# Top-k in an encoder step: a bit search for each row's k-th score and a count of ties in place of eight maxima at a time, and all indexer work moved into the projection stage

## What was changed

The search keeps one 32-bit threshold per row. For each bit from the top down, one VectorE pass over the row's scores (`is_ge`, with the sum along the row as a second output) counts the scores at or above the threshold, and two operations on a few columns set or clear the bit. After 32 bits the threshold is the k-th score. `choose` then makes the mask in six passes, a running sum among them, which lets in as many keys equal to the threshold, in order, as are still wanted. The scores of all seven ranks are made in `block_c_in` (16 items more there, none in the mixer) and kept side by side, ranks 3 to 6 over the place of the indexer queries; the weight ring of that stage has four slots instead of five. The mixer no longer turns the indexer keys. Ranks 0 to 2 are searched for 18 bits in `block_c_in` (three passes beside each tile of the last two chunks), for 12 more ahead of the mixer's first head, and for the last two in its first six heads; the passes of ranks 3 to 6 (128) lie in heads 18 to 65, and their masks are made in heads 66 to 77. In a step the search now comes behind the head's own operation.

```diff
-def rounds(m):
-
-    return (TOPK if C_RANKED[m] < SAMPLE else TOPK_SAMPLE) // 8
-
-
-ROUND_TILES = 7
-ROUNDS_BEFORE = 2 * ROUND_TILES
-ROUNDS_AHEAD = 5
-RING = 3
-IDX_WIDTH = [max(nkeys(t) for t in C_RANKED[n::RING]) for n in range(RING)]
+def chosen(m):
+
+    return TOPK if C_RANKED[m] < SAMPLE else TOPK_SAMPLE
+
+
+
+FIRST_RANKS, LAST_RANKS = range(0, 3), range(3, len(C_RANKED))
+BITS = 32
...
+        idx = [top.take(f"idx_scores{m}", [P, w]) for m, w in zip(FIRST_RANKS, first_widths)]
+        NR = len(C_RANKED)
+        edge, miss = [top.take(n, [P, NR], I32) for n in ("search_edge", "search_miss")]
+        counts, spare = [top.take(n, [P, NR]) for n in ("search_counts", "search_spare")]
+        seen = top.take("search_seen", [P, 2, SEQ], U8, 1)
+        over_qi, at = qi[:].rearrange("p t c -> p (t c)"), 0
+        scored = [x[0:rows(t)] for x, t in zip(idx, C_RANKED)]
+        for m in LAST_RANKS:
+            n = nkeys(C_RANKED[m])
+            scored.append(over_qi[:, at:at + n])
+            at += n
+        searched = (scored, edge, miss, counts, spare, seen)
...
-    def find(self, dve, ranks):
-
-        for m in ranks:
-            if m in self.last:
-                dve.wait_ge(self.chain, self.last[m])
-            self.step(m, dve.max(self.eight(m), self.scored(m)))
-
-    def mark(self, dve, ranks):
-
-        for m in ranks:
-            dve.wait_ge(self.chain, self.last[m])
-            self.step(m, dve.match_replace(self.scored(m), self.eight(m), self.scored(m), TAKEN))
-
-    def take(self, dve, ranks):
-
-        self.find(dve, ranks)
-        self.mark(dve, ranks)
-
-    def close(self, dve, m):
-
-        dve.wait_ge(self.chain, self.last[m])
-        self.step(m, dve.tensor_scalar(self.scored(m), self.scored(m), TAKEN, MASKED, ALU.not_equal, ALU.mult))
+                dve.memset(out[0:CHUNK, nk - CHUNK:nk], BARRED).then_inc(self.barred, 1)
+
+    def wait_scores(self, eng, ranks):
+        eng.wait_ge(self.mixed, IDX_HEADS * ranks.stop)
+        eng.wait_ge(self.barred, sum(C_RANKED[m] < SAMPLE for m in range(ranks.stop)))
...
+class Search:
+
...
+    def __init__(self, nc, c, tag, searched):
+        self.scored, self.edge, self.miss, self.counts, self.spare, self.seen = searched
+        self.chain = c(nc.semaphore(tag + "search_steps"))
+        self.steps = 0
...
+    def unit(self, dve, ranks, u):
+
+        n = len(ranks)
+        step, m = u // n, ranks[u % n]
+        r, nk = rows(C_RANKED[m]), nkeys(C_RANKED[m])
+        if u % n == 0:
+            self.settle(dve)
+        else:
+            dve.wait_ge(self.chain, self.steps - 1)
+        self.step(dve.tensor_scalar(self.seen[0:r, u % n % 2, 0:nk], self.scored[m], self.edge_of(m), -float(chosen(m)), ALU.is_ge, ALU.add,
+                                    accum_out=self.counts[0:r, m:m + 1]))
+        if u % n < n - 1:
+            return
+        bit = BITS - 1 - step
+        cols = slice(ranks[0], ranks[-1] + 1)
+        self.settle(dve)
+        self.step(dve.tensor_scalar(self.miss[:, cols], self.counts[:, cols], 0.0, -1.0 if bit == BITS - 1 else float(1 << bit),
+                                    ALU.is_lt, ALU.mult))
+        self.settle(dve)
+        self.step(dve.scalar_tensor_tensor(out=self.edge[:, cols], in0=self.miss[:, cols], scalar=(1 << bit) >> 1,
+                                           in1=self.edge[:, cols], op0=ALU.bitwise_xor, op1=ALU.bitwise_xor))
+
+    def choose(self, dve, m, part, tied, run, ones):
+
+        t = C_RANKED[m]
+        r, nk = rows(t), nkeys(t)
+        x, edge, spare = self.scored[m], self.edge_of(m), self.spare[0:r, m:m + 1]
+        tied, run = tied[0:r, 0:nk], run[0:r, 0:nk]
+        self.settle(dve)
+        if part == 0:
+            self.step(dve.tensor_scalar(self.seen[0:r, 0, 0:nk], x, edge, -float(chosen(m)), ALU.is_gt, ALU.add, accum_out=spare))
+            self.step(dve.tensor_scalar(tied, x, edge, None, ALU.is_equal))
+        elif part == 1:
+            self.step(dve.tensor_tensor_scan(run, ones[0:r].to_broadcast([r, nk]), tied, spare, ALU.mult, ALU.add))
+        else:
+            self.step(dve.scalar_tensor_tensor(out=tied, in0=run, scalar=0.0, in1=tied, op0=ALU.is_le, op1=ALU.mult))
+            self.settle(dve)
+            self.step(dve.scalar_tensor_tensor(out=x, in0=x, scalar=edge, in1=tied, op0=ALU.is_gt, op1=ALU.add))
+            self.settle(dve)
+            self.step(dve.tensor_scalar(x, x, 1.0, -MASKED, ALU.subtract, ALU.mult))
+
...
-    ITEMS_AT = {4: [(0, i) for i in range(IDX_HEADS)], 5: [(1, 0), (1, 1)], 6: [(1, 2), (1, 3)],
-                7: [(2, 0), (2, 1)], 8: [(2, 2), (2, 3)]}
-
-    item_banks = lambda m, i: [4 + i] if m == 0 else [4 + i % 2 * 2, 5 + i % 2 * 2]
+
+    NR = len(C_RANKED)
+    TURN_HI, TURN_LO, TURN_Q, ITEMS = 3, 6, 8, 12
+    items_at = lambda x: [divmod(x - ITEMS, IDX_HEADS)] if ITEMS <= x < ITEMS + IDX_HEADS * NR else []
+    beside_at = {TURN_HI: [("hi", n) for n in range(3)], TURN_LO: [("lo", n) for n in range(3)]}
+    for m in range(NR):
+        beside_at[TURN_Q + m] = [("q", m)]
+    place, before, owner, at = {}, {}, {}, 0
+    for x in range(ITEMS + IDX_HEADS * NR):
+        for use in beside_at.get(x, []) + [("item", m, i) for m, i in items_at(x)]:
+            n = -(-nkeys(C_RANKED[use[1]]) // COLS) if use[0] == "item" else 1
+            at += at % n
...
                 st.split_hi(act, n)
+
+            def q_high(m):
+                r = rows(C_RANKED[m])
+                if m >= 2:
+                    act.wait_ge(q_turned, m - 1)
+                act.copy(qi_tok[0:r, m % 2, :, 0], heads_of(qi[:, C_RANKED[m]], r)).then_inc(qi_hi_made, 1)
+
...
-                act.copy(qiS[:, m, :, 0:r], banks[Q_BANKS[m]].rearrange("p (b q) -> p b q", q=P)[:, :, 0:r]).then_inc(q_copied, 1)
-            for t in range(NT):
-                if t == NT - 1:
-                    for n in st.next_pieces(1):
-                        st.split_hi(act, n)
-                for m, i in ITEMS_AT.get(t, []):
+                copy_key_quad(act.copy, ki_hh, bank_of(("hi", n)), quad).then_inc(hi_copied, 1)
+            for x in range(TURN_Q, ITEMS + IDX_HEADS * NR):
+                if TURN_Q <= x < TURN_Q + NR:
+                    m = x - TURN_Q
+                    r = rows(C_RANKED[m])
+                    act.wait_ge(q_turned, m + 1)
+                    act.copy(qiS[:, m, :, 0:r], bank_of(("q", m)).rearrange("p (b q) -> p b q", q=P)[:, :, 0:r]).then_inc(q_copied, 1)
+                    if m + 2 < NR:
+                        q_high(m + 2)
+                for m, i in items_at(x):
                     ranking.relu(act, m, i)
+                if 0 <= x - 4 * (NT - 1) < 4:
+                    st.split_hi(act, 8 + x - 4 * (NT - 1))
             for j in range(2, len(chunks)):
                 for n in st.next_pieces(j):
                     st.split_hi(act, n)
...
                         dve.tensor_copy(wi[0:r, t], bank[:, n * HD:IDX_W]).then_inc(read, 1)
                     elif j >= 2:
                         if g == 2 * NT:
-                            dve.wait_ge(ranking.mixed, RING * IDX_HEADS)
+                            for x in range(4 * NT, ITEMS + IDX_HEADS * NR):
+                                mixes(x)
+                            ranking.wait_scores(dve, range(NR))
                         rope(dve, link, bank.rearrange("p (h d) -> p h d", d=HD), table[0:r, t], turn, 8)
...
                                 dve.wait_ge(lo_turned, n + 1)
-                                copy_key_quad(dve.tensor_copy, ki_ll, banks[LO_BANKS[n]], quad).then_inc(lo_copied, 1)
-                        for m, i in ITEMS_AT.get(t, []):
-                            ranking.mix(dve, m, i)
-                        if t > min(ITEMS_AT):
-                            for _ in range(2):
-                                ranking.take(dve, [0])
+                                copy_key_quad(dve.tensor_copy, ki_ll, bank_of(("lo", n)), quad).then_inc(lo_copied, 1)
+                        if t < NT - 1:
+                            for x in range(4 * t, 4 * t + 4):
+                                mixes(x)
                     elif j >= 2:
-
-                        x = t + ROUND_TILES * (j - 2)
-                        if t < ROUND_TILES:
-                            ranking.take(dve, [0, 1] if x < rounds(0) - 8 else [1])
-            ranking.close(dve, 0)
+                        n = len(FIRST_RANKS)
+                        for u in range(n * (g - 2 * NT), n * (g - 2 * NT + 1)):
+                            search.unit(dve, FIRST_RANKS, u)
 
...
 
-    items_at = [[] for _ in range(HP * NT)]
-    mixes_at = [[] for _ in range(HP * NT)]
-    rounds_at = [[] for _ in range(HP * NT)]
-    for m in range(RING, NR):
-        for i, (x_item, x_mix) in enumerate([(-2, 0), (-1, 1), (2, 3), (3, 4)]):
-            items_at[HP * m + x_item].append((m, i))
-            mixes_at[HP * m + x_mix].append((m, i))
-
-    def spread(m, count, lo, hi):
```

(152 more changed lines are left out.)

240 lines of the change are left out of this document (67 added, 173 removed).

## The computation

```python
def indexer_scores(qi, wi, ki):
    s = jnp.einsum('bqhd,bsd->bqhs', qi, ki)
    return jnp.einsum('bqhs,bqh->bqs', jax.nn.relu(s), wi) * (IDX_DIM ** -0.5 * IDX_HEADS ** -0.5)

# prompt, for each block of 128 queries
sc = indexer_scores(qiblk, wblk, ki)
sc = jnp.where((key_chunk[None, :] <= q_chunk[:, None])[None], sc, -jnp.inf)
_, idx = lax.top_k(sc, k_sel)                       # k_sel = 256
o = selected_attention(q, k[idx], v[idx], valid)    # softmax over the chosen keys
# sample: the same over 256 cached keys and 64 own keys, k_sel = 80
```

## Where the time went without the edit

| what | before |
|---|---|
| median of the runs (lowest to highest) | 2792.15 us (2790.41 to 2799.64) |
| the profiled execution's own span | 2790.9 us |
| busy: TensorE, VectorE, ScalarE | 2646.1, 1546.9, 922.8 us |
| first mask-and-maximum operation of the mixer (L1921) starts at | 1439.2 us |
| first one that reads a mask of chosen keys, last one | 1508.0, 1869.7 us |
| TensorE busy of 1250 to 1300, VectorE busy of the same 50 us | 50.00, 30.50 us |
| TensorE busy of 1500 to 1550 at granted clock 0.50, VectorE busy | 49.83, 42.35 us |
| VectorE, 128x1024: all 1,024 columns multiplied and added with a tile (L1374) | 1285 ns |
| VectorE, 128x512 rope operations (L373, L374 and L375 together, then L1578) | 685 + 413 + 413, then 693 ns |
| ScalarE, exponential over 1,024 columns (L1850), copy of 512 columns (L1812) | 1154, 584 ns |

### One profiled run, no edit

One profiled execution on the slowest core, in us unless ns is written; L12 is line 12 of the kernel. 1 busy time (PEld: TensorE's weight loads), 2 busy tenths in 40 slices (PEclk: granted clock), 3 DMA queues, 4 the chain that ended last, 5 costly groups with the idle time before them and its releaser, 6 DMA issues. The chain is left out here.

```text
span 2790.9 us, 36346 instructions
## 1 busy us (share of the span) xinstructions
PE 2646.1 (95%) x14198; PEld 2323.7 (83%) x14198; DVE 1546.9 (55%) x2793; ACT 922.8 (33%) x1762; POOL 175.6 (6%) x168
## 2 busy tenths in 40 slices
PE   7999999999999999979969988899999999999996
PEld 6778789989899999868757777887898999999895
DVE  2445363444444444566889799963634444444535
ACT  3207343323222222322044555562532222223231
POOL 0300040000000000300020000000400000000003
PEclk9999999999999999989965898899999999999998
DMA  4110311101010101131100000003110101011011
GB/s 136 46 41 1 115 49 45 61 30 60 30 60 30 60 30 45 61 94 31 44 8 1 1 1 1 1 30 121 59 46 31 60 30 59 31 42 48 30 46 65
DMA packets 81279, 124.25 MB, mean 45 GB/s; under 512 B 6224, under 2 KB 54736, under 8 KB 81168
## 3 DMA queue, kind: packets, MB, share of 16 engines
q1 hardware_dynamic: 81168, 122.74, 13.4%
HBM read 110.98 MB, written 11.75 MB: 44 GB/s over the span
## 5 line engine op out<-in xcount | busy, mean ns | idle before, releaser
L1213 PE MATMUL psum<-xt_hi,layer_w_hi 128*128 128x384 f32 (+1 forms) x1536 | 505.5, 329 | 3.2 <-DVE xt_lo L847 3.2
L1215 PE MATMUL psum<-xt_hi,layer_w_lo 128*128 128x384 f32 (+1 forms) x1536 | 505.0, 329 | 0.0
L1214 PE MATMUL psum<-xt_lo,layer_w_hi 128*128 128x384 f32 (+1 forms) x1536 | 504.9, 329 | 0.0
L1128 DVE TENSOR_TENSOR act<-psum,act 128x512 f32<-128x512 f32 x540 | 366.2, 689 | 233.6 <-PE psum L1251 230.7
L1249 PE MATMUL psum<-layer_w_hi,layer_h_split 128*128 128x512 f32 x1024 | 400.0, 391 | 2.8 <-DVE layer_h_split L1116 1.6
L1250 PE MATMUL psum<-layer_w_lo,layer_h_split 128*128 128x512 f32 x1024 | 399.3, 390 | 0.0
L1251 PE MATMUL psum<-layer_w_hi,layer_h_split 128*128 128x512 f32 x1024 | 399.1, 390 | 0.0
L1116 DVE TENSOR_TENSOR layer_h_split<-layer_h_raw,layer_h_split 128x384 fp32r<-128x384 f32 (+1 forms) x192 | 98.4, 512 | 352.8 <-ACT layer_h_split L1029 352.8
L1213 PEld LDWEIGHTS psum<-xt_hi,layer_w_hi 128*128 128x128 f32 x1536 | 288.3, 188 | 4.7 <-DVE xt_lo L847 3.5
L1214 PEld LDWEIGHTS psum<-xt_lo,layer_w_hi 128*128 128x128 f32 x1536 | 288.4, 188 | 1.3
L1215 PEld LDWEIGHTS psum<-xt_hi,layer_w_lo 128*128 128x128 f32 x1536 | 288.4, 188 | 0.0
(11 more groups left out here) (215 smaller groups left out, 4067.5 us busy)
## 6 DMA issues: line engine op xcount, KB each, us to landing
layer_w_raw<-in_ff_w SPq DMA_DIRECT2D x64, 1024.0 KB, 6.3
ab_in_w_raw<-in_ab_w_in SPq DMA_DIRECT2D x12, 512.0 KB, 4.5
c_in_w_raw<-in_c_w_in SPq DMA_DIRECT2D x12, 512.0 KB, 3.9
ab_in_xt_raw<-in_xT SPq DMA_DIRECT2D x8, 512.0 KB, 4.2
layer_resid<-in_x SPq DMA_DIRECT2D x16, 256.0 KB, 2.8
x_scratch<-act SPq DMA_DIRECT2D x8, 512.0 KB, 2.6
layer_resid<-x_scratch SPq DMA_DIRECT2D x16, 256.0 KB, 2.7
out_y_prompt<-act SPq DMA_DIRECT2D x8, 512.0 KB, 2.6
```

The source lines that it names most:

```text
L1128: dve.tensor_tensor(acc, banks[4 + g % 4][0:r], acc, ALU.add).then_inc(y_read, 1)
L1213: pe.matmul(out, w1_hi[:, k, w], xt_hi[:, k, a:b], start=(k == 0), stop=False)
L1214: pe.matmul(out, w1_hi[:, k, w], xt_lo[:, k, a:b], start=False, stop=False)
L1215: mm = pe.matmul(out, w1_lo[:, k, w], xt_hi[:, k, a:b], start=False, stop=(k == KT - 1))
```

## Measured

Change in run time: -0.34%.

| what | before | after |
|---|---|---|
| median of 11 runs (lowest to highest) | 2790.41 us (2786.03 to 2799.64) | 2781.74 us (2778.24 to 2785.30) |
| span of the profiled execution | 2790.9 us | 2777.7 us |

The changed kernel takes 0.9966 of the time before (95% interval 0.9955 to 0.9976): 8.7 us less by the medians.

A forecast was written before the change was run, and what follows sets the result against it. VectorE bound the attention heads before, TensorE the projection stage and the late heads after. 2792 - 55 + 15 + 8 + 5 = 2765 us, about 2735 with the fast pass, weighted 2757; 8 in 10 between 2720 and 2797.

The forecast's parts named there:

- What a pass costs: VectorE's search passes: with a sum at MAX8's pace, 1220 ns for 1,024 columns; 100 to 120 us saved on VectorE.
- masks and bit steps: VectorE's search: 40 us for these, beside about 200 us of passes with the 224 reads of the sum.
- The late heads: Tiles of 896 to 384 keys: some 267 us from 1605 become 200 to 215 at TensorE's pace; 50 to 60 gained.
- The projection stage: Projection stage, bound by TensorE: about 15 us given back for moved items, about 8 more in its last two chunks.
- The two priced parts: Projection stage: 16 items of 52 matmuls with turns, about 15 us; last two chunks with passes and weight splits, about 8.
- The stretch ahead of the first head: Before the first head: 36 passes take some 38 us beside 34 of preparation; 5 lost together with the first three tiles.
- The first three tiles a little slower: First three tiles, bound by VectorE at clock 0.50 before, get a little slower; within the 5 us lost.
- The weight on the fast pass: Whole kernel: weighing in a pass at tensor_scalar pace, about 2735 us, moved the forecast from 2765 to 2757.
- The gain of a fast pass: Search at tensor_scalar pace, 681 ns: saves about 190 us on VectorE; kernel about 2735 us instead of 2765.
- The strongest counter-way: Early tiles and tile 7 wait for VectorE, ScalarE holds later heads; only 20 us back, about 2805; slower overall 0.11.

## Looking back

### Why the prediction was wrong

The direction was right and the measured 2781.74 us lies in the range of 2720 to 2797, but the forecast gain of 35 us was four times the measured 8.7.

**The cause of the outcome.** VectorE is free in the late heads, because the search is lighter and is done earlier, and this saves 57 us between the first and the last head; 42 us of that are paid back before the first head, and 2 behind the last. That leaves 13 us between the two profiled executions, one a little slow and one a little fast, and 8.7 by the medians. With the rounds of the last four tiles left out of the kernel before, it took 45.9 us less and its tiles of 896, 768 and 640 keys 59.1, 52.6 and 45.1 us instead of 76.4, 64.5 and 60.8 (the changed kernel: 55.7, 49.0 and 44.0): most of the gain is that VectorE's rounds are gone from there. About 6 us of it is a low clock in the one execution of before that was profiled, and how much the lighter search would give without its earlier place, no run shows. The payback is a longer projection stage (31.3 us) and a later first head behind it (10.8 us), with four parts, each measured by itself (the last one in the kernel before):

- The 36 search passes ahead of the first head: without them the changed kernel took 18.0 us less and its first head came 16.5 us earlier. Moved into the first heads instead they made it 19.8 us slower: they are on the path there too, and cost more.
- The indexer scores of the last four ranks in the projection stage: without them 15.6 us less, the first head 12.8 us earlier.
- The 54 passes beside the last two projection chunks: without them 8.7 us less, the first head 7.5 us earlier.
- The fifth slot of the weight ring, given up for room: the kernel before with four slots took 11 us more, its first head 8.2 us later.

The four shifts of the first head add up to 45.0 us, where 42.1 were to be explained. They are not strictly additive, each is read from one execution and uncertain by about 2 us, and the passes stand where the kernel before had some rounds of its own.

**Step by step.**

- *What a pass costs* was right. It was forecast at the pace of the old search for the eight largest, 1220 ns for 1,024 columns; it took 1267 ns and 75 for reading the sum. Of the forecast 100 to 120 us saved on VectorE 93.2 came: masks and bit steps, put at 40 us, took 39 and 24.
- *The late heads, 50 to 60 us gained with TensorE as the limit*, was right in its mechanism, and its size came partly by luck. The tiles of 896 to 384 keys took 52.8 us less, 199.4 us where 200 to 215 were forecast. But they were said to take 267 us from 1605 on before; they took 252.2 from 1620.2 on (TensorE's first scores of the 896-key tile start at 1619.0). With that start the same sum gives 37 to 52 us. The price per TensorE record, 0.131 us, was busy time over count (46.70 us, 357 records); the same quotient at 1700 us of after is 0.124 (47.45 us, 382 records), and only with TensorE's short waits it is 0.131 (50 us over 382). The tiles of 512 and 384 keys gained nothing (29.4 and 21.1 us before, 29.7 and 21.0 after). Tile 7, which the sum left out, gave 6.0 us more.
- *The projection stage, 15 + 8 = 23 us given back*, was 31.3 us. The two priced parts came near their measurements, 12.8 and 7.5 us; what the sum left out is the ring of four slots, named in the change and given no price, 8.2 us. This is the first step that failed. Its sign, though not its size, stood in the trace before: TensorE already waited 7.5 us there for split weights, and a shallower ring was likely to lengthen that wait.
- *The stretch ahead of the first head*, sized at 38 us of passes beside 34 of preparation, about 4 of the 5 us put down as lost there and in the first three tiles, was 10.8 us. This is the second step that failed: the passes took 41.6 us with the start of the mixer, and the kernel before needed 30.8 us, not 34, which would have made it some 7 us even with the forecast's own pass. The sum said 27 us less in all and the two traces 13.2: 8.3 us of the difference are the projection stage, 6.8 this stretch, and the rest nearly cancels.
- *The first three tiles a little slower* was right in size: 1.6 us. They were said to be VectorE's before, which holds for tiles 0 and 1 (49.86 of 50 us from 1450); the sample tile was TensorE's at clock 0.50 (49.83 of 50 us from 1500, VectorE 42.35) and became VectorE's.
- *The weight on the fast pass* took 8 us off the sum, from 2765 to 2757. Without it the miss would have been 17 us instead of 25. The gain of a fast pass, 30 us in the forecast, was not far off: the changed kernel with passes that carry no sum took 2757.59 us, 24.2 us less. (The forecast's 2735 us for it missed by 23, mostly for the same reasons as the 2765.) Less came of it ahead of the first head, 5.9 us, where VectorE's operations then wait for GpSimd's.

The strongest counter-way named had VectorE crowded and TensorE at its low clock through tile 7 (the prompt tile of 1,024 keys), and ScalarE holding the heads behind. VectorE was crowded (48.71 of 50 us at 1550 us, clock 0.53), but only to the end of the sample tile: in tile 7 TensorE was at clock 0.98 (1600 to 1650 us) and the tile took 62.0 us against 68.0. Behind it TensorE was nearly full (47.45 of 50 us at 1700), so ScalarE (32.28) did not set the pace.

### What to carry to other kernels

Work taken off a full engine pays only in the stretch where that engine set the pace; work moved to make room for it has to be priced where it lands, in that stage's own limit. Price the small print as well: a ring with one slot less made the first head 8 us later here, as much as 54 search passes did. And before moving work out of an idle-looking gap, ask whether the engine is full on both sides of it: the gap ahead of the first head was the cheapest place for those passes.

### What the runs showed of the hardware

**The sum along the row nearly halves the pace of a compare.** The same comparison of 1,024 fp32 scores with uint8 output took 1267 ns and 75 ns for reading the sum with the sum, and 739 ns without. The Trainium skill, "VectorE: DVE Perf Modes", section "The perf-mode tier table", lists fp32 tensor_scalar in SBUF at 2x and tensor_reduce at 1x; the plain compare's 739 ns agrees with the first, and the pass with a sum, 1267 ns, ran at the second's pace: as slow as the multiply-and-add that reads two tensors (1285 ns).

**A short VectorE operation can last as long as a long one of GpSimd beside it.** In the mixer of the changed kernel (timeline, start and us):

```profile
1441.17 2.39 POOL L1842 TENSOR_TENSOR c_mix_q_split<-act,c_mix_q_split 128x1024 fp32r<-128x1024 f32 x1
...
1442.16 1.43 DVE L1435 TENSOR_SCALAR c_search_miss<-c_search_counts 128x3 int32<-128x3 f32 x1
```

```profile
1490.54 2.40 POOL L1842 TENSOR_TENSOR c_mix_q_split<-act,c_mix_q_split 128x1024 fp32r<-128x1024 f32 x1 [31.05 <-ACT c_mix_q_split L1868]
...
1490.72 2.56 DVE L1454 SCALAR_TENSOR_TENSOR c_mix_tied<-c_mix_tied_so_far,c_mix_tied 64x320 f32<-64x320 f32 x1
1493.32 0.54 DVE L1456 SCALAR_TENSOR_TENSOR c_idx_scores<-c_idx_scores,c_search_edge,c_mix_tied 64x320 f32<-64x320 f32 x1
```

Three columns took 1.43 us instead of 0.17 and ended as the GpSimd operation did (1443.59 and 1443.56); 320 columns took 2.56 us and a like operation right behind it, with GpSimd idle, 0.54. The passes with a sum in the same stretch kept their 1.27 us. By the Trainium skill, "GPSIMD Engine Reference", section "Specifications", GpSimd's SBUF interfaces are shared with VectorE, with contention for instructions in a two-port mode or with two SBUF inputs; the trace agrees, as the operation on 320 columns has two inputs in SBUF, and the pass with a sum, with one input and the slow pace, did not collide.

**A running sum is the slowest of the mask's passes**: 2.34 us for 1,024 columns, about twice a two-input pass over as many (1.21 and 1.29 us).

Not tried: five slots in the changed kernel, whose room is full, a different place for the passes of ranks 3 to 6, and the old rounds made as early as these passes.
